# Chunk rows in two PSUM banks for every head, products and transposes in a ring of two banks

**Profiler page.** One profiled execution on the slowest core, in us unless ns is written; L12 is line 12 of the kernel. 1 busy time (PEld: TensorE's weight loads), 2 busy tenths in 40 slices (PEclk: granted clock), 3 DMA queues, 4 the chain that ended last, 5 costly groups with the idle time before them and its releaser, 6 DMA issues.

```text
span 3683.4 us, 57236 instructions; the slowest of 8 cores (3659.1 to 3683.4 us)
## 1 busy us (share of the span) xinstructions
PE 3306.1 (90%) x21030; PEld 2043.8 (55%) x21030; DVE 1326.4 (36%) x2489; ACT 933.0 (25%) x1850; POOL 362.0 (10%) x445
## 2 busy tenths in 40 slices
PE   4999888878588799999999996899699999999993
PEld 2877555555154455555555553555366666666662
DVE  3220334243434232332233254655223332332255
ACT  4534354443313411001100115133410011001111
POOL 0000101101103300000000005102400000000001
PEclk8999999998589899999999997999799999999997
DMA  6634364545436733333333329644853333333329
GB/s 166 148 59 87 93 170 117 144 126 150 143 75 140 161 69 69 68 63 65 69 69 69 66 47 203 142 94 84 191 92 69 69 69 68 66 66 68 68 47 206
DMA packets 122958, 371.64 MB, mean 101 GB/s; under 512 B 8876, under 2 KB 60336, under 8 KB 98224
## 3 DMA queue, kind: packets, MB, share of 16 engines
q0 software_dynamic: 53280, 237.39, 36.6%
q1 hardware_dynamic: 69408, 130.59, 10.8%
HBM read 492.40 MB, written 75.83 MB: 154 GB/s over the span
## 4 chain that ended last, share of the span: by engine, by line
PE 79%; DMA 7%; DVE 5%; issue 3%; ACT 3%; POOL 1%; SPq 0%; DVEq 0%; ACTq 0%; POOLq 0%
PE bank L419 27%; PE bank L404 25%; PE bank L855 6%; PE bank L389 6%; PE bank L1401 5%; DMA ACC<-hscr 4%; PE bank L872 4%; PE bank L436 2%; DMA ACC<-xinT 2%; PE bank L942 1%; DVE ACC L578 1%; POOL ACC L766 1%; ACT SCR L1048 1%; DVE ACC L1164 1%; DVE ACC L1121 1%
## 5 line engine op out<-in xcount | busy, mean ns | idle before, releaser
L404 PE MATMUL bank<-XNT,WB 128*128 128x384 bf16 (+1 forms) x4800 | 802.3, 330 | 43.5 <-DVE R L519 38.9
L419 PE MATMUL bank<-R,WB 128*128 128x384 bf16 (+1 forms) x4992 | 823.1, 327 | 8.6 <-ACT bank L680 7.2
L404 PEld LDWEIGHTS bank<-XNT,WB 128*128 128x128 bf16 x4800 | 473.2, 99 | 370.8 <-issue 60.6
L419 PEld LDWEIGHTS bank<-R,WB 128*128 128x128 bf16 x4992 | 488.5, 98 | 338.9 <-issue 11.5
L695 ACT ACTIVATE R<-R 128x384 bf16<-128x384 bf16 (+1 forms) x384 | 199.5, 524 | 1482.8 <-DVE R L519 1482.8
L529 DVE TENSOR_TENSOR ACC<-ACC,bank 128x384 f32<-128x384 f32 (+1 forms) x672 | 374.1, 557 | 454.0 <-PE bank L419 454.0
L519 DVE SCALAR_TENSOR_TENSOR R<-bank,ACC 128x384 bf16<-128x384 f32 (+1 forms) x384 | 214.2, 561 | 784.2 <-PE bank L404 726.7
L757 POOL DMA_DIRECT2D WB<-wst x143 | 77.2, 540 | 1887.6 <-PE bank L404 700.1
L855 PE MATMUL bank<-WB,XNT 128*128 128x256 bf16 (+1 forms) x2080 | 245.7, 276 | 2.9 <-DVE MISC L1608 1.5
L404 PE MATMUL bank<-XNT,MISC 128*128 128x384 bf16 (+1 forms) x1344 | 227.2, 330 | 22.4 <-DVE R L519 17.2
L855 PEld LDWEIGHTS bank<-WB,XNT 128*128 128x128 bf16 (+1 forms) x2080 | 199.7, 98 | 38.8 <-issue 7.5
(11 more groups left out here) (239 smaller groups left out, 2689.2 us busy)
## 6 DMA issues: line engine op xcount, KB each, us to landing
WB<-wst POOLq DMA_DIRECT2D x155, 1024.0 KB, 8.0
MISC<-wst POOLq DMA_DIRECT2D x35, 1024.0 KB, 8.0
ACC<-sc SPq DMA_DIRECT2D x64, 512.0 KB, 5.2
o_cs<-ACC SPq DMA_DIRECT2D x64, 512.0 KB, 3.5
ACC<-hscr POOLq DMA_DIRECT2D x28, 768.0 KB, 10.3
hscr<-ACC SPq DMA_DIRECT2D x20, 768.0 KB, 9.1
hscr<-ACC SPq DMA_DIRECT2D x16, 784.0 KB, 7.7
ACC<-xinT SPq DMA_DIRECT2D x16, 584.0 KB, 6.6
```

The costliest lines, as they stand in the source:

```text
L404: ins = e.matmul(pt[:, :n], lhsT=w[:, kc, 128 * (f % 2):128 * (f % 2) + 128], rhs=XNT[:, kc, cols], start=(kc == 0), stop=(kc == 15))
L419: ins = e.matmul(pt[:, :n], lhsT=w[:, kc, 128 * (c % 4):128 * (c % 4) + 128], rhs=HID[:, r % 2, kc, cols], start=(kc == 0), stop=(kc == 7))
```

**Old kernel.**

| what | value |
|---|---|
| time, median of 3 runs | 3685.74 us (3681.12 to 4126.34) |
| time of the profiled execution | 3685.03 us |
| its span on the slowest core | 3683.4 us (cores: 3659.1 to 3683.4) |
| TensorE (PE) busy | 3306.1 us, 90% |
| VectorE (DVE) busy | 1326.4 us, 36% |
| ScalarE (ACT) busy | 933.0 us, 25% |
| mean granted TensorE clock of that core | 0.947 |

**Reference program.**

```python
def step(carry, xs):
    C, n, m = carry
    qc, kc, vc, lic, lfc = xs
    ...
    scores = jnp.einsum('blhd,bshd->bhls', qc, kc) * jnp.exp(dmat - m_t[..., None])
    num = (jnp.einsum('bhls,bshe->blhe', scores, vc)
           + jnp.einsum('blhd,bhde->blhe', qc, C) * w_inter.transpose(0, 2, 1)[..., None])
    den = jnp.sum(scores, axis=-1) + w_inter * jnp.einsum('blhd,bhd->bhl', qc, n)
    denom = jnp.maximum(jnp.abs(den), jnp.exp(-m_t)).transpose(0, 2, 1)[..., None]
    h = num / denom
    ...
    C_new = carry_w[..., None, None] * C + jnp.einsum('bhs,bshd,bshe->bhde', decay, kc, vc)
    n_new = carry_w[..., None] * n + jnp.einsum('bhs,bshd->bhd', decay, kc)
    return (C_new, n_new, m_new), h
...
hf = h * lax.rsqrt(jnp.mean(h * h, axis=-1, keepdims=True) + EPS) * head_g...
gate = jax.nn.sigmoid(o)
out = (hf * gate).reshape(B, T, H * MLSTM_DV) @ w_out
```

**Change tried.** The ring of projections and transposes has two banks, 0 and 1, instead of three. Bank 2 goes to the rows: even chunks use bank 4 and odd chunks bank 2, for all heads. Head 3's transposes take the ring in turn like those of the other heads.

```diff
-        ring = [Ring(), Ring(7), Ring(3)]
+        ring = [Ring(), Ring(7), Ring(2)]
...
             e.wait_ge(*at(("nb", h, i)))
-            pt = ptake(e, ("A", h, i), 1 if h == 3 and i % 2 else BA)
+            pt = ptake(e, ("A", h, i), 2 if i % 2 else BA)
             e.matmul(pt[:L, :], lhsT=STb[:L, :L], rhs=vd[:L, t, :], start=True, stop=False)
...
         def turn_pe(e, h, i):
             t, L, j = chunks[i]
             key = ("oT", h, i)
-            pt = ptake(e, key, 2 * (i % 2) if h == 3 else None)[:, 0:256].bitcast(BF16).rearrange("p (j n) -> p j n", j=4)
+            pt = ptake(e, key)[:, 0:256].bitcast(BF16).rearrange("p (j n) -> p j n", j=4)
...
-        ring[:], sqr[:] = [Ring(), Ring(7), Ring(3)], [Ring(3), Ring(2)]
+        ring[:], sqr[:] = [Ring(), Ring(7), Ring(2)], [Ring(3), Ring(2)]
```

**Predicted.** TensorE was taken to fill the time in heads 0 to 2, 146.17 of 175 us in one stretch. New waits 51, tighter turns 2, less 19 gained, gave +34 us or 3720 us, trimmed to 3716 us, range 3694 to 3740.

**Outcome.** Change in run time: +1.9%.

The changed kernel takes 3757.28 us (median of 4 runs, 3749.26 to 3864.61) against 3685.39 us before: the ratio is 1.0192, with a 95% interval of 1.0168 to 1.0215. It is 72 us slower, more than twice the 30 us that were forecast, and outside the range.

The account below looks back on a forecast made before the run.

Parts of the forecast that it names:

- main cause: Second product of each next chunk: new wait of about 2.1 us for the transpose's bank, 27 x 1.9 = 51 us.
- small terms: Short key transposes in the smaller ring: tighter turns may cost 2 us, an estimate.
- The gain of the second row bank: Row product, heads 0 to 2: only it slips into the 53.5 us wait, gaining about 24 x 0.8 = 19 us.
- The step that failed: Whole sum, 51 + 2 - 19 = +34 us: waits and tighter turns, with no term for a change in TensorE's clock.
- slack on the path: End of the sum: a little taken off 3720 us for slack not seen, giving 3716 us.

**Why the prediction was wrong.**

The prediction was 3716 us (3694 to 3740); 3757.28 us came, against 3685.39 us before. The direction was right, and so was the main cause; the clock of TensorE was missing from the sum, and its small terms were too small.

**The main cause, foreseen.** With two banks in the ring, the second product of each chunk gets the bank of the last chunk's transposes, which VectorE empties (L1175) only after a mask and two state updates. The forecast was 27 waits of about 2 us, net 51 us. Measured were 27 waits of 2.0 us, 54.1 us in place of 2.0 us, so 52.1 us. That they are the cause is shown: with the whole change kept and only VectorE's write-out of the transposes moved ahead of those updates, the waits went, rounds 1 to 3 (those with products and chunks side by side) became 80.8 us shorter, and the kernel took 0.9964 of the time before (3667.16 to 3674.31 us), while the whole change takes 1.0192; the same move in the kernel before gave 0.9992, nothing. With the smaller ring alone, and rows in one bank, the kernel took 3766.53 us, more than with the whole change.

**The gain of the second row bank, about right.** The forecast was that TensorE, no longer held in front of the row product, gains 19 us and not the whole 53.5 us of this wait, since the transposes behind the row product need the same VectorE result. In the trace 53.5 us of waits before the row product became 59.6 - 32.4 = 27.2 us more before the transposes, a gain of 26.3 us. Part of that seems to be the clock's, as a slower product in front leaves less to wait: the wait before the transposes was 1.53 us behind a product of 1.91 us, and 0.84 us behind one of 2.43 us. With two row banks and three ring banks, against a like kernel with one row bank, these waits fell by 53.5 - 36.5 = 17.0 us; 8.9 us came back as waits for ScalarE, TensorE's busy time fell by 6.4 us at a higher clock, and the time fell by 15.5 us. The wait for a result moved to the next instructions that need this result.

**The step that failed: TensorE's clock stands in no term.** The sum counted waits alone and took every product at its old duration. In rounds 1 to 3 the granted clock fell from 0.96 to 0.93 or 0.94, and the same instructions kept TensorE busy for 20.6 us longer. Of two products of 16 matmuls, each right behind a new wait of 2.04 us, one took 2.58 us and one 1.91 us. The clock's two levels are seen alone in two places: 1.00 (2.4 GHz) over one chunk of round 1, and 0.50 (1.2 GHz) over the whole of round 4, before and after the change; a round at 0.93 is read as a mix of them. When the new waits were taken away, by VectorE's order alone, 29.8 us of busy time went with them. The Trainium skill says that a gate sets this clock by how busy TensorE has been of late ("TensorE: Matmul & The Clock Gate", § Part 1: The HAM clock gate); the traces agree, as the same instructions were busy for longer where the idle time was longer.

**The small terms, too small.** The tighter ring outside this one place was put at 2 us. It came to 6.5 us in round 0, where waits for the bank are 1.9 us longer in front of the first products (L1608) and 1.7 us longer in front of the key transposes and queries, and the clock went from 1.00 to 0.97. In rounds 1 to 3 there are 10.1 us more of waits around the key transposes (L864 +9.6, the row's transposes L956 for L1078 +3.2, the key and query products L872 -2.7) and 6.0 us of products that wait for ScalarE's gates (L995). With the third bank given back in round 0 and behind the chunk steps of rounds 1 to 3, round 0 took its old 108.9 us, and the time fell to 3746.8 us, an amount that the times alone do not resolve.

**The sum.** Waits of rounds 1 to 4: +52.1 (product) - 26.3 (rows) + 10.1 + 6.0 + 0.9 (the sample's products, L942) = +42.8 us. With 20.6 us of clock and 6.5 us of round 0 that is +69.9 us, against 69.1 us between the ends of the five rounds in the two traces. The forecast had +34 us of waits where +42.8 us came, nothing for the 20.6 us of clock, and no term of its own for round 0. The larger part of the miss is the clock. The 4 us taken off the forecast "for slack on the path" had no row behind them and went the wrong way.

**What to carry to other kernels.**

Before a bank is taken from a ring, write down the order of takes for one whole period and look up, for each take, who empties the bank that it gets and what that engine does first; here one transpose in a ring of two met one late write-out. The cure cost no bank: move the write-out to a place in the engine's order where its input is long ready. And a new gap in front of TensorE is to be priced with the clock: here 51 us of idle time in three rounds, when they went, took 30 us of busy time with them.

**What the runs showed of the hardware that was not expected.**

Short gaps cost clock even where products fill most of the time. These are round 2 of four kernels, with the same instructions of TensorE (for the ring alone, core 3):

| kernel | round 2, us | busy, us | idle, us | clock |
|---|---|---|---|---|
| whole change, write-out first | 164.1 | 138.53 | 25.6 | 0.98 |
| before | 170.7 | 141.87 | 28.8 | 0.96 |
| whole change | 191.3 | 149.21 | 42.1 | 0.93 |
| ring of two alone | 197.2 | 149.89 | 47.3 | 0.92 |

The first and the third row differ only in the order of VectorE and show the cause. The table is no fine scale: in the kernel before with the write-out first, rounds 1 to 3 had clocks of 0.98, 0.96 and 0.95 at 28.3, 28.5 and 33.1 us of idle time.

Inside round 1 of the whole change, the clock by chunk was this (the stretches start and end within 1.4 us of the start of a chunk's second product):

```profile
442.50:456.40 13.90, 9.59 (x68) 6.73 (x68) 6.33 (x14) 4.25 (x9) 0.94 (x2) 0.88 0.23 76
456.40:467.90 11.50, 7.94 (x68) 6.04 (x68) 5.17 (x12) 4.25 (x9) 0.00 (x0) 1.00 0.27 93
467.90:481.30 13.40, 9.89 (x68) 6.58 (x68) 5.17 (x12) 5.97 (x13) 2.42 (x3) 0.87 0.68 158
481.30:495.00 13.70, 9.91 (x68) 6.78 (x68) 4.54 (x12) 6.92 (x15) 0.92 (x1) 0.88 0.23 77
```

The chunks have the same 68 matmuls and like gaps, 2.0 or 2.4 us before the second product and 0.8 to 1.5 us before the transposes. From the start of one second product to that of the next it is 12.6, 11.5, 13.5 and 14.4 us. The one of 11.5 us runs at full clock, the others at 0.87 or 0.88 over their stretches, so where a low stretch falls differs from chunk to chunk. Why one is spared was not tried.
